# Decoder trunk with expert gathers on one core: ScalarE and VectorE one pair behind TensorE, scores and output projections in two steps

## What was changed

TensorE and the DMA queue of SyncE still follow `gather_steps(g)`. ScalarE and VectorE follow `later_steps(g)`, the same list shifted by one pair; what would be the last pair of a stage comes in the first pair of the next. A projection to queries and the product with the sub-keys (`scores`) become the steps `query` and `sc` in neighbouring pairs. The two halves of an output projection, one step `begun` before for all but the first tile, become `begun` and `finished` in neighbouring pairs, followed by `normed` and `mixed` in the next two. The waits for `x1T` and `x2T` to be copied out move from the step that transposes to the first product that reads the copy. The places of the steps are set anew. The opening keeps its order.

```diff
+    def scores(g, n, batch):
+        for i, kind in enumerate(("query", "sc")):
+            placed.append(((batch + i) / 2, (kind, g, n)))
     for n in range(1, 4):
-        chain([("scores", g, n)], SCORES_AT[n - 1], SCORES_AT[n - 1])
+        scores(g, n, SCORES_AT[n - 1])
...
-        chain([(float(kind == "normed"), (kind, min(g, 1), (g + 1) % 2)) for kind in ("begun", "normed", "mixed")],
-              *MIXED_AT)
-        chain([("scores", g + 1, 0)] + choice_steps(g + 1, 0), *NEXT_AT)
+        for batch, kind in zip(MIXED_AT, ("begun", "finished", "normed", "mixed")):
+            placed.append((batch / 2, (kind, min(g, 1), (g + 1) % 2)))
+        scores(g + 1, 0, SCORES_NEXT)
+        chain(choice_steps(g + 1, 0), *NEXT_AT)
...
-SCORES_AT = (0.3, 2.0, 8.0)
-DELTA_AT = (2.6, 24.3)
-ATTEND_AT = (2.6, 25.0)
-MIXED_AT = (25.1, 26.6)
-NEXT_AT = (28.0, 30.4)
+SCORES_AT = (0, 4, 15)
+DELTA_AT = (2.6, 24.0)
+ATTEND_AT = (2.6, 24.3)
+MIXED_AT = (49, 50, 51, 52)
+SCORES_NEXT = 53
+NEXT_AT = (27.5, 29.1)
...
+def later_steps(g):
+
+    before = gather_steps(g - 1)[-1:] if g else [[]]
+    return before + gather_steps(g)[:-1]
...
                 x_transposed(("x1T", layer, t), t)
-                for n in range(2):
-                    eng.wait_ge(*ps.taken("x1T", layer, t, n))
-
-            def scores(g, n):
-                t = g % 2
+
+            def query(g, n):
                 w = weights_here("query", g, n)
-                products(("query", g, n), [[(w[:, k, c * P:(c + 1) * P], xTb(k, t)) for k in range(KB)]
+                if n == 0:
+                    for i in range(2):
+                        eng.wait_ge(*ps.taken("x1T", g // 2, g % 2, i))
+                products(("query", g, n), [[(w[:, k, c * P:(c + 1) * P], xTb(k, g % 2)) for k in range(KB)]
                                            for c in range(4)])
+
+            def sc_products(g, n):
                 eng.wait_ge(sk_land, 16 * (4 * g + n + 1))
                 eng.wait_ge(*ps.taken("query", g, n))
                 products(("sc", g, n), [[(head(qhT, c), head(skb, c))] for c in range(4)])
...
                 elif kind == "begun":
                     half_mixed(a, b, 0)
-                    if a + b:
-                        half_mixed(a, b, 1)
...
         # ScalarE
-                for i, steps in enumerate(gather_steps(g)):
+                for i, steps in enumerate(later_steps(g)):
                     row_weights(g, i)
...
         # VectorE
-                for i, steps in enumerate(gather_steps(g)):
+                for i, steps in enumerate(later_steps(g)):
                     dot_rows(g, i)
```

More of the change, by code:

```diff
@@ L249, in fills @@
         return [(("query", a, b), 4 + b % 2, 1), (("sc", a, b), 2 + b % 2, 1)]
+    if kind == "query":
+        return [((kind, a, b), 4 + b % 2, 1)]
+    if kind == "sc":
+        return [((kind, a, b), 2 + b % 2, 1)]
     if kind == "x2":
@@ L318, in step_weights @@
         return [("query", a, b)]
+    if kind == "query":
+        return [(kind, a, b)]
     if kind == "slice":
@@ L625, in step_loads @@
                         small_loads()
-                if st[0] == "scores":
+                if st[0] in ("scores", "query"):
                     load_sub_keys(st[1], st[2])
@@ L833, in x2 @@
                 x_transposed(("x2T", t), t)
-                for n in range(2):
-                    eng.wait_ge(*ps.taken("x2T", t, n))
             def kv_slice(t, f, n):
                 w = weights_here("kvq", t, f, n)
+                if (f, n) == (0, 0):
+                    for i in range(2):
+                        eng.wait_ge(*ps.taken("x2T", t, i))
                 products(("kvq", t, f, n), [[(xTb(k, t), w[:, k, :]) for k in range(KB)]], SLICE)
@@ L922, in step @@
                 elif kind == "scores":
-                    scores(a, b)
+                    query(a, b)
+                    sc_products(a, b)
+                elif kind == "query":
+                    query(a, b)
+                elif kind == "sc":
+                    sc_products(a, b)
                 elif kind == "x2":
@@ L1043, in z, with query_out, sc_out @@
                 copy_out(("z", n), zs[t][:, s * SLICE:(s + 1) * SLICE], func=ACT.Silu)
-            def scores(g, n):
+            def query_out(g, n):
+                copy_out(("query", g, n), qhT[:, :])
+            def sc_out(g, n):
                 turn = 4 * g + n
-                copy_out(("query", g, n), qhT[:, :])
                 if turn >= 2:
@@ L1122, in step @@
                 elif kind == "scores":
-                    scores(a, b)
+                    query_out(a, b)
+                    sc_out(a, b)
+                elif kind == "query":
+                    query_out(a, b)
+                elif kind == "sc":
+                    sc_out(a, b)
                 elif kind == "gates":
```

## What the kernel has to compute

```python
def peer_ffn(x, w_query, sub_keys, u_tab, v_tab):
    def block(xb):                                     # 128 tokens
        qh = (xb @ w_query).reshape(t_blk, PEER_HEADS, 2, PEER_QDIM // 2)
        sc = jnp.einsum('thcd,hckd->thck', qh, sub_keys)
        top_s, top_i = lax.top_k(sc, PEER_TOPK)
        ...                                            # 16 best of the 16 x 16 sums: idx, best_s
        gate = jax.nn.softmax(best_s, axis=-1)
        u = jnp.take(u_tab, idx, axis=0)
        act = jax.nn.gelu(jnp.einsum('thkd,td->thk', u, xb), approximate=False)
        vsel = jnp.take(v_tab, idx, axis=0)
        return jnp.einsum('thk,thkd->td', gate * act, vsel)
    return lax.map(block, xt).reshape(b, s, d)

for layer in range(2):
    h = deltanet_mixer(...) if layer == 0 else dilated_mixer(...)
    x = layer_norm(ALPHA * x + h, ln_mix_g[layer], ln_mix_b[layer])
    x = layer_norm(ALPHA * x + peer_ffn(x, ...), ln_ffn_g[layer], ln_ffn_b[layer])
```

## The kernel as it stood

| | us |
|---|---|
| median of 3 runs (lowest, highest) | 1949.68 (1949.53, 1952.81) |
| profiled execution, its own time | 1955.94 |
| its span | 1954.1 |
| busy in the span: PE, DVE, ACT, POOL | 1407.6, 1384.2, 563.4, 589.6 |
| expert rows `ring<-peer_uv,idx`, from issue to landing, median | 10.1 |
| mean of one row's dot product on VectorE (L1534), of one row's addition (L1545) | 1.222, 1.283 |

### Profiler output for the unedited kernel

One profiled execution on the slowest core, in us unless ns is written; L12 is line 12 of the kernel. 1 busy time (PEld: TensorE's weight loads), 2 busy tenths in 40 slices (PEclk: granted clock), 3 DMA queues, 4 the chain that ended last, 5 costly groups with the idle time before them and its releaser, 6 DMA issues.

```text
span 1954.1 us, 15777 instructions
## 1 busy us (share of the span) xinstructions
PE 1407.6 (72%) x4730; PEld 783.4 (40%) x4730; DVE 1384.2 (71%) x2905; ACT 563.4 (29%) x1439; POOL 589.6 (30%) x516
## 2 busy tenths in 40 slices
PE   8988855766676689679768679958868666655565
PEld 7766443443433344434334254544334333311111
DVE  2544278799987865594687876486478878898876
ACT  2322125222232222241152222243134232221221
POOL 0000032344442322242143322133234234444451
PEclk9989887878887899889988689979989777877776
DMA  5240298999999899999999989999999979999995
GB/s 193 114 172 1 96 394 331 371 364 400 347 393 392 319 423 426 421 359 423 424 403 423 362 343 425 424 370 383 424 419 404 421 304 391 409 384 399 394 423 215
DMA packets 86948, 688.13 MB, mean 352 GB/s; under 512 B 9664, under 2 KB 9920, under 8 KB 12624
## 3 DMA queue, kind: packets, MB, share of 16 engines
q0 software_dynamic: 73728, 536.90, 67.9%
q1 hardware_dynamic: 13136, 150.21, 18.7%
HBM read 686.03 MB, written 1.05 MB: 352 GB/s over the span
## 4 chain that ended last, share of the span: by engine, by line
DMA 34%; DVE 28%; PE 22%; issue 10%; ACT 3%; POOL 2%; SPq 0%; DVEq 0%; ACTq 0%; POOLq 0%
DMA ring<-peer_uv,idx 32%; PE banks L674 13%; DVE acc L1545 7%; DVE ring L1534 7%; PE banks L948 4%; PE banks L801 3%; POOL ring L651 2%; DVE cand L1187 2%; DVE arena L1187 2%; DMA wbuf<-shared_w_kv 1%; PE banks L812 1%; DVE expert L1424 1%; DVE topi L1352 1%; DVE scores L1355 1%; PE banks L664 1%
## 5 line engine op out<-in xcount | busy, mean ns | idle before, releaser
L651 POOL DMA_INDIRECT ring<-peer_uv,idx x512 | 589.4, 1151 | 1331.3 <-DVE acc L1545 884.1
L948 PE MATMUL banks<-ring,diag 128*128 128x512 f32 x1024 | 618.7, 742 | 303.3 <-ACT diag L1152 291.9
L1534 DVE CUSTOM_DVE_ANT_0 ring<-ring,x_rows 128x1024 f32<-128x1024 f32 x512 | 614.6, 1222 | 294.8 <-DMA ring<-peer_uv,idx 290.5
L948 PEld LDWEIGHTS banks<-ring,diag 128*128 128x128 f32 x1024 | 217.2, 231 | 623.2 <-ACT diag L1152 416.7
L1545 DVE SCALAR_TENSOR_TENSOR acc<-ring,wts,acc 128x1024 f32<-128x1024 f32 x252 | 323.3, 1283 | 12.2 <-ACT wts L1147 11.8
L674 PE MATMUL banks<-wbuf,xT 128*128 128x512 f32 x640 | 291.1, 609 | 12.3 <-DMA wbuf<-shared_w_kv 6.7
L1145 ACT ACTIVATE gel<-dots 128x2 f32<-128x2 f32 x256 | 51.9, 203 | 821.2 <-DVE dots L1534 820.9
L674 PE MATMUL banks<-xT,wbuf 128*128 128x128 f32 (+1 forms) x1344 | 206.8, 318 | 27.6 <-DVE x_rows L1187 23.7
L674 PEld LDWEIGHTS banks<-xT,wbuf 128*128 128x128 f32 x1344 | 193.8, 203 | 50.0 <-issue 37.5
L674 PEld LDWEIGHTS banks<-wbuf,xT 128*128 128x128 f32 x640 | 123.3, 196 | 166.0 <-issue 148.4
L976 ACT ACTIVATE arena<-banks 128x512 f32<-128x512 f32 (+2 forms) x128 | 75.2, 598 | 233.3 <-PE banks L674 150.9
(11 more groups left out here) (147 smaller groups left out, 945.7 us busy)
## 6 DMA issues: line engine op xcount, KB each, us to landing
wbuf<-shared_w_kv SPq DMA_DIRECT2D x24, 2048.0 KB, 11.8
wbuf<-peer_w_query SPq DMA_DIRECT2D x15, 2048.0 KB, 11.8
wbuf<-attn_w_q SPq DMA_DIRECT2D x12, 2048.0 KB, 11.7
wbuf<-dn_w_in SPq DMA_DIRECT2D x8, 2048.0 KB, 8.4
ring<-peer_uv,idx POOLq DMA_INDIRECT x512, 10.1
wbuf<-attn_w_out SPq DMA_DIRECT2D x4, 2048.0 KB, 12.0
ring<-dn_w_out SPq DMA_DIRECT2D x2, 2048.0 KB, 15.2
sub_keys_t<-peer_sub_keys SPq DMA_DIRECT2D x16, 256.0 KB, 7.8
```

The source lines that it names most:

```text
L651: eng.indirect_dma_start(row(q), None, uv_tab[g // 2], bass.IndirectOffsetOnAxis(ap=idx[:, at:at + 1], axis=0))\
L948: ins = eng.matmul(banks[:, c * SLICE:(c + 1) * SLICE], lhsT=diag[:, (turn % DIAGS) * P:(turn % DIAGS + 1) * P], rhs=row(q)[:, D + c * SLI ...
L1534: eng.tensor_tensor_reduce(up, up, xtile(g % 2), 1.0, 0.0, ALU.mult, ALU.add, dots[:, k:k + 1]).then_inc(dotted, 1)
```

## Measured

The kernel now needs 0.95% more time.

| | before | after |
|---|---|---|
| median (lowest, highest), us | 1951.04 (1949.53, 1952.81) | 1966.28 (1965.01, 1972.08) |
| ratio to before, 95% interval | | 1.0095 (1.0073 to 1.0116) |
| span of the profiled execution, us | 1954.1 | 1970.3 |
| mean granted clock of TensorE | 0.847 | 0.835 |

The changed kernel is slower by 15 us, or 0.95%. The forecast was 1935 us, faster. The medians are of four runs each; the profiled executions, 1955.94 us before and 1972.08 us after, lie 5 to 6 us above them.

The account below looks back on a forecast made before the run. Transfers were taken as the floor in the gather stages, VectorE close behind; a gain of at most 23 us less 8 us for the lag's cost left 15 us, giving 1935 us, range 1903 to 1964 us.

Parts of the forecast that it names:

- That transfers and VectorE set the time: In the gather stages transfers are the floor with VectorE close behind; attention's products run at 425 GB/s, DeltaNet at 364 GB/s.
- The price of TensorE's late additions, put at 8 us: In chained steps (DeltaNet's inverse, attention's heads) TensorE adds the odd row later, freeing its ring place later; 8 us off the gain.
- the strongest way to the other side: Odd rows freed a pair late, GpSimd lacks places in the DeltaNet stage: 1970 us; chance of slower 0.26.
- The gain, put at up to 23 us: Waits taken away in the DeltaNet stage (about 13 us) and at three stage starts (some 10 us): 23 us at most.
- The DeltaNet stage, 13 us: VectorE idle for 2.23 of 50 us in the DeltaNet stage, about 13 us over its some 300 us, counted as gain.
- The stage starts, 10 us: At three stage starts the query product holds ScalarE 4.40 us and VectorE's addition 3.31 us; some 10 us in all.

## Afterwards

### Why the prediction was wrong

**The main cause.** TensorE adds the odd row of pair i only behind the steps of pair i. With ScalarE and VectorE a pair late, TensorE stands in such a step until VectorE has done its part one pair on, and the odd row's place in the ring of 8 comes free late. GpSimd waited 403.6 us for TensorE's additions in place of 85.4 us, and the kernel went from 1951.04 to 1966.28 us. With TensorE's additions moved forward by one pair, which puts the three engines in step again except at the ends of a stage, the wait was 67.7 us and the kernel took 1946.8 us, beside 1953.05 us for the one before. With the additions a pair late in the kernel before, and no other edit, it took 2005.1 beside 1954.9 us, 2.5% more.

Moving the additions also changes how long TensorE waits in its chained steps (54.7 us before its transposes in the kernel before, 77.5 us in the changed one, 52.6 us with the additions moved forward), so these runs alone don't say by which way the time is lost. VectorE's waits do for the DeltaNet stage: it waited 55.0 us for expert rows to land in place of 33.1 us, and 15.2 us for the other engines in place of 19.4 us, while the stage grew by 18.5 us. With the lag alone, at the old places of the steps, the same holds in each of the first three stages: VectorE's wait for rows grew by 20.2, 21.3 and 20.1 us, and the stages by 16.8, 17.9 and 15.8 us. In the two attention stages of the changed kernel it doesn't. The third stage grew by 11.8 us, but VectorE waited for rows as long as before (104.2 us before, 101.4 us after) and longer for ScalarE's copies (3.3 and 15.7 us; 10.1 us with the additions moved forward). What set the time there is open.

**That transfers and VectorE set the time** held in the DeltaNet stage. VectorE was busy for 333.16 of its 390 us and the transfers ran at 372 GB/s; after the change they ran at 355 GB/s, and that stage grew the most. It was less true of the two attention stages than a window at 425 GB/s made it look: as a whole they ran at 403 and 401 GB/s, fell to 399 and 391 GB/s, and grew by 4.3 and 11.8 us.

**The price of TensorE's late additions, put at 8 us, is the step that failed.** The prediction named the mechanism, and as the strongest way to the other side it gave 1970 us, 4 us above the measured time, with 20 us of loss in the DeltaNet stage, where 18.5 us were measured. But it took a third of the gain off for it and called the case with 1970 us the less likely one. Measured, the price is the distance between the changed kernel and the same with the additions a pair forward: ratios 1.0095 and 0.9971, so 0.0124 of 1951 us, some 24 us (16 to 32 us by the ends of the two intervals). The rows of the kernel before gave no such price. That GpSimd waited 884.1 us for VectorE's additions and a mere 85.4 us for TensorE's says only that the odd rows were nearly always free in time: the ring gives out its 8 places in order, and the later of the two releases rules. How much a later release costs the wait doesn't tell. It grew by 84.8, 121.1 and 120.1 us in the first three stages, and they grew by 18.5, 4.3 and 11.8 us.

**The gain, put at up to 23 us, was over-sized.** With the additions a pair forward the kernel is faster than before by 0.29% (0.09 to 0.49%), which is 2 to 10 us, and of the lag only the part at the stage ends is left in it. Two terms stood in the gain.

- *The DeltaNet stage, 13 us:* it took VectorE's idle time in one window for waits that the lag takes away. In the whole stage VectorE was idle for 56.8 us, and 33.1 us of that was waiting for rows to land, which a lag can't shorten; 19.4 us was waiting for the other engines. The change took 4.2 us of these away, and 10.8 us of ScalarE's wait to copy out transposes (29.9 to 19.1 us), and neither showed in the time. Over the whole span VectorE's wait for the gates went from 50.5 to 47.2 us, and to 51.9 us with the lag alone. Taking the gates is a round trip from VectorE to ScalarE and back inside one step; both engines are shifted by the same pair, so their distance stays what it was. ScalarE's wait for the products ahead of it, 150.9 us, lay in the attention stages (66.5 and 68.7 us). It rose to 182.9 us, but fell to 138.7 us with the lag alone, and was 165.9 us with the new places and no lag: the places of the steps moved it more than the lag did.
- *The stage starts, 10 us:* these came about nearly as forecast. VectorE's waits ahead of its additions went from 12.2 to 0.4 us in all, and the three gaps between stages from 53.6 to 45.4 us, 8.2 us less.

**The new places were not spoken of as a term.** Without the lag, new places and divided steps measured 1.0004. The lag alone cost 2.94%, the whole change 0.95%, so the new places are worth some 2% once the lag is there. Part of it is seen: with the old places the indices for the next stage come late, and GpSimd waited 26.3 us for them at three stage starts. With the old places, and TensorE's additions moved forward so that all three engines simply do every step a pair later, the kernel still took 0.96% more than before; with the new ones, 0.29% less.

**What it was not.** ScalarE waited 68.5 us, up from 11.5 us, for TensorE to free one of two diagonals. With four diagonals that wait was gone and the kernel took 1979.7 us, no better. Nor was TensorE slower at its additions: one product took 730 ns on average after and 742 ns before, though the mean granted clock of the run went from 0.847 to 0.835.

The Trainium skill, Perfetto Trace Analysis, section Optimization Strategy, says that the same gap repeating on an engine that should be saturated can mean that there is not enough memory for the next tile, by number of buffers or size of tiles. By that rule this trace agrees as to the place, since the transfers fell where GpSimd stood before a ring of 8; but the number of places was 8 before and after. What had changed was when TensorE gave them back, and its additions a pair earlier in its program undid the loss. Whether more places would have done so too was not tried.

### What to carry to other kernels

When consumers are to run behind a producer, look first for what the producer frees in between. An engine works its program off in order, so to set its steps a slot ahead is to set everything between them, such as the release of a shared buffer, a slot behind. Write down for each engine the order counted from the shared buffer before you call something a lag: an edit that "keeps the lag and moves the release" may be the old order, one slot later. A wait that is small in the profile says that this release is not the last to come; it doesn't say what it costs once it is. To tell whether a late release or a late step loses the time, read what the engine near the limit waits for. A lag takes away waits between the shifted engines and the one ahead, not a round trip between two engines that are shifted alike, and what lay in the last slots of a stage has to move forward with it.

### What the runs showed of the hardware

Nothing of the chip was unexpected; two sizes were. With the transfers near their limit, one late kind of row among two cost 2.5% of the whole kernel. And one product of TensorE that stood for 4.47 us before its operand, with the additions queued behind it, left GpSimd idle for 8.74 us.
